# One-token modulation product: four partial sums over k instead of four column chunks, and four selection matmuls instead of one

## The edit

A matmul now covers a whole piece of 256 columns. The k-tiles are dealt round over the four 32-column strips of the array (k mod 4), so that each strip holds the sum of two k-tiles, and a unit has 16 matmuls of 256 columns where it had 32 of 128. ScalarE copies 128x512 instead of 128x128. The turn is four matmuls, each with a 128x128 block of the copy as stationary operand and `sel` (128x2) as moving one; `sel` has ones where the four strips hold the same vector, so that these matmuls also add the four partial sums. `sel` is made by four small VectorE instructions in the start, and TensorE waits for it ahead of its first unit. All units multiply each piece as it lands, and release it by itself.

```diff
--- before.py
+++ after.py
@@ -125,6 +125,7 @@
         vec = sb("vec", [P, NVEC])
         mats = sb("mats", [P, len(MATS), P])
         cond = sb("cond", [P, DT, 32])
+        sel = sb("sel", [P, 2])
         modv = sb("modv", [P, 2, 48, 2])
         gain = sb("gain", [P, 2, 2, 2, DT])
         eps = sb("eps", [P, 1])
@@ -708,38 +709,30 @@
 
 
 
-        def ada_chunks_pe(out, w, chunks):
-
-            for k in range(DT):
-                for q in chunks:
-                    m = nc.tensor.matmul(out[32 * q:32 * q + 32, 0:P], cond[:, k, :], w[q // 2][:, k, P * (q % 2):P * (q % 2) + P],
-                                         start=(k == 0), stop=(k == DT - 1))
-            return m
-
         def ada_pe(l, c, bank=None):
             out = take(("ada", l, c), bank)
-            keys = [(("ada", l, c), i) for i in range(2)]
-            if l == 0 and c in START_ADA:
-                for i, key in enumerate(keys):
-                    w = weights(key)
-                    ada_chunks_pe(out, {i: w}, (2 * i, 2 * i + 1)).then_inc(pe_done, mark("pe", ("ada", l, c), used(key)))
-            else:
-                w = [weights(key) for key in keys]
-                ada_chunks_pe(out, w, range(4)).then_inc(pe_done, mark("pe", ("ada", l, c), *[used(key) for key in keys]))
+            for i in range(2):
+                w = weights((("ada", l, c), i))
+                for k in range(DT):
+                    j = 32 * (k % 4)
+                    m = nc.tensor.matmul(out[j:j + 32, 256 * i:256 * i + 256], cond[:, k, :], w[:, k, :],
+                                         start=(k < 4), stop=(k >= DT - 4))
+                m.then_inc(pe_done, mark("pe", ("ada", l, c), used((("ada", l, c), i))))
 
         def ada_turn_pe(l, c, bank=None):
             nc.tensor.wait_ge(act_done, at(("ada_rows", l, c)))
             out = take(("ada_turned", l, c), bank)
-            picks = mat("ident").rearrange("p (q r) -> p q r", r=32)[:, :, 0:2]
-            nc.tensor.matmul(out[:, 0:8].rearrange("p (q s) -> p q s", s=2), ada_rows[:, c % 2, 0:P], picks,
-                             start=True, stop=True).then_inc(pe_done, mark("pe", ("ada_turned", l, c)))
+            for j in range(4):
+                m = nc.tensor.matmul(out[:, 2 * j:2 * j + 2], ada_rows[:, c % 2, 128 * j:128 * j + 128], sel[:, :],
+                                     start=True, stop=True)
+            m.then_inc(pe_done, mark("pe", ("ada_turned", l, c)))
 
         def ada_act(l, c):
             nc.scalar.wait_ge(pe_done, at(("ada", l, c)))
             order = [*START_ADA, *range(4, 12)] if l == 0 else range(12)
             if order.index(c) >= 2:
                 nc.scalar.wait_ge(pe_done, at(("ada_turned", l, order[order.index(c) - 2])))
-            nc.scalar.copy(ada_rows[:, c % 2, 0:P], bank_of(("ada", l, c))[:, 0:P]).then_inc(
+            nc.scalar.copy(ada_rows[:, c % 2, :], bank_of(("ada", l, c))).then_inc(
                 act_done, mark("act", ("ada_rows", l, c), ("free", ("ada", l, c))))
 
         def ada_dve(l, c):
@@ -936,6 +929,7 @@
         def start_pe():
             nc.tensor.wait_ge(consts_loaded, 32)
             nc.tensor.wait_ge(act_done, at(("cond",)))
+            nc.tensor.wait_ge(dve_done, at(("sel", 3)))
             ada_pe(0, 2)
             first_means_pe(norms["n0"][0])
             first_means_pe(norms["n0"][1])
@@ -949,6 +943,11 @@
             nc.vector.memset(gla_buf()["w1"][:, :, 16:32], 0.0).then_inc(dve_done, mark("dve", ("w1_gap",)))
             nc.vector.memset(cond[:, :, :], 0.0).then_inc(dve_done, mark("dve", ("cond0",)))
             nc.vector.wait_ge(consts_loaded, 32)
+            nc.vector.tensor_copy(sel[:, :], mat("ident")[:, 0:2]).then_inc(dve_done, mark("dve", ("sel", 0)))
+            for j in range(1, 4):
+                nc.vector.wait_ge(dve_done, at(("sel", j - 1)))
+                nc.vector.tensor_tensor(sel[:, :], sel[:, :], mat("ident")[:, 32 * j:32 * j + 2], ALU.add).then_inc(
+                    dve_done, mark("dve", ("sel", j)))
             ctx_part, main_part = norms["n0"]
             for key, src, sq, *_rest in (ctx_part, main_part):
                 for k in range(1, 6):
```

## What the kernel has to compute

```python
def ada_modulation(cond, w, b):
    m = jax.nn.silu(cond) @ w + b
    return jnp.split(m, 6, axis=-1)

for i in range(DEPTH):                      # DEPTH = 2, D_MODEL = 1024
    sh1, sc1, g1, sh2, sc2, g2 = ada_modulation(c, w_ada[i], b_ada[i])
    csh1, csc1, cg1, csh2, csc2, cg2 = ada_modulation(c_ctx, w_ada[i], b_ada[i])
    h = modulate(x, norm_mix[i], sh1, sc1)
    hc = modulate(xc, norm_mix[i], csh1, csc1)
    ...                                     # mixer, then a gated convolutional FFN
```

## Baseline

| | |
|---|---|
| median of 3 runs | 3965.21 us (3964.03 to 3968.45) |
| profiled execution, its own time | 3968.45 us |
| its span in the trace | 3966.7 us |
| TensorE (PE) busy | 3773.7 us, 95% |
| weight loads (PEld) busy | 2967.2 us, 75% |
| VectorE (DVE) busy | 2041.6 us, 51% |
| ScalarE (ACT) busy | 1425.4 us, 36% |
| mean granted TensorE clock | 0.986 |
| chain that ended last | PE 80%, DVE 8%, ACT 4% |

### One profiled run, no edit

The page is one execution under the profiler, slowest core; times in us unless marked ns, Lnnn a source line. Parts: engine busy times, 40 slices in busy tenths (PEclk is TensorE's granted clock), DMA queues, the critical chain, the costliest instruction groups (busy, mean ns, idle before and its releaser), DMA issues.

```text
span 3966.7 us, 49707 instructions
## 1 busy us (share of the span) xinstructions
PE 3773.7 (95%) x20226; PEld 2967.2 (75%) x20226; DVE 2041.6 (51%) x3190; ACT 1425.4 (36%) x2364; POOL 57.7 (1%) x115
## 2 busy tenths in 40 slices
PE   7998999999989899999999999899998999999999
PEld 6776788888855557887777677688877776877887
DVE  4553454454533326556785544543368765354434
ACT  4323332222344424333244453422233445443222
POOL 0000000000000000000010000000000000000000
PEclk9999999999999999999999999999999999999999
DMA  6321534233210012332322133233332222322331
GB/s 210 100 82 47 157 93 128 91 112 101 76 39 20 24 56 76 100 98 86 109 88 71 42 96 101 63 106 100 94 111 74 78 64 75 106 75 85 96 96 64
DMA packets 400240, 346.22 MB, mean 87 GB/s; under 512 B 11984, under 2 KB 367824, under 8 KB 399888
## 3 DMA queue, kind: packets, MB, share of 16 engines
q1 hardware_dynamic: 393056, 321.71, 26.7%
q0 software_dynamic: 6960, 21.34, 1.9%
HBM read 330.96 MB, written 2.10 MB: 84 GB/s over the span
## 4 chain that ended last, share of the span: by engine, by line
PE 80%; DVE 8%; ACT 4%; issue 2%; ACTq 0%; DVEq 0%
PE ps L452 53%; PE ps L463 4%; PE ps L465 3%; PE ps L464 3%; DVE WL L414 2%; PE ps L2374 1%; PE ps L2352 1%; ACT WH L406 1%; PE ps L1961 1%; PE ps L1974 1%; PE ps L689 1%; PE ps L690 1%; PE ps L691 1%; PE ps L620 1%; DVE arena_m L2625 1%
## 5 line engine op out<-in xcount | busy, mean ns | idle before, releaser
L414 DVE TENSOR_TENSOR WL<-ring,WH 128x2048 fp32r<-128x2048 f32 (+4 forms) x245 | 498.0, 2033 | 378.8 <-ACT WH L406 378.4
L406 ACT CAST WH<-ring 128x2048 fp32r<-128x2048 f32 (+4 forms) x245 | 415.5, 1696 | 395.2 <-PE ps L452 314.2
L452 PE MATMUL ps<-MH,WH 128*128 128x512 f32 (+1 forms) x1024 | 400.3, 391 | 8.1 <-DVE WL L414 8.1
L452 PE MATMUL ps<-ML,WH 128*128 128x512 f32 (+1 forms) x1024 | 399.7, 390 | 0.0
L452 PE MATMUL ps<-MH,WL 128*128 128x512 f32 (+1 forms) x1024 | 399.6, 390 | 0.0
L452 PE MATMUL ps<-IH,WH 128*128 128x512 f32 (+1 forms) x880 | 328.0, 373 | 7.0 <-DVE modv L748 3.2
L452 PE MATMUL ps<-IL,WH 128*128 128x512 f32 (+1 forms) x880 | 325.4, 370 | 0.0
L452 PE MATMUL ps<-IH,WL 128*128 128x512 f32 (+1 forms) x880 | 324.8, 369 | 0.0
L463 PE MATMUL ps<-MH,WH 128*128 128x512 f32 x768 | 321.6, 419 | 0.0
L465 PE MATMUL ps<-MH,WL 128*128 128x512 f32 x768 | 301.5, 393 | 0.0
L464 PE MATMUL ps<-ML,WH 128*128 128x512 f32 x768 | 300.1, 391 | 0.0
(11 more groups left out here) (338 smaller groups left out, 7016.4 us busy)
## 6 DMA issues: line engine op xcount, KB each, us to landing
ring<-in_w_in SPq DMA_DIRECT2D x62, 1024.0 KB, 5.1
ring<-in_w_ada SPq DMA_DIRECT2D x48, 1024.0 KB, 8.1
ring<-in_ffn_w_up SPq DMA_DIRECT2D x88, 512.0 KB, 5.2
ring<-in_w_gu SPq DMA_DIRECT2D x88, 512.0 KB, 5.2
ring<-in_ffn_w_down SPq DMA_DIRECT2D x28, 768.0 KB, 4.9
ring<-in_w_down SPq DMA_DIRECT2D x28, 768.0 KB, 4.4
ring<-in_gla_w_in SPq DMA_DIRECT2D x24, 512.0 KB, 3.9
arena_m<-arena_m POOLq DMA_DIRECT2D x72, 128.0 KB, 2.9
```

The source lines that it names most:

```text
L406: nc.scalar.copy(split_slot(key, WH), raw_slot(key)).then_inc(act_done, mark("act", ("rounded", k)))
L414: nc.vector.tensor_tensor(split_slot(key, WL), raw_slot(key), split_slot(key, WH).bitcast(F32), ALU.subtract).then_inc(dve_done, mark("dve ...
L452: m = nc.tensor.matmul(out, l, r, start=(i == 0), stop=(i == len(pairs) - 1))
```

## Forecast, written ahead of the run

Where the change acts, TensorE was taken to set the end. Turns +7.9 us in the FFN and +5.3 in the mixer, less 1.5 for waits and 2 at the start, gave +9.7: 3975 us, between 3967 and 3983.

## Measured

Change in run time: +0.56%.

The change took 3988.86 us (median of 4, 3985.57 to 3990.62) against 3964.62 us for the kernel before: ratio 1.0056, 95% interval 1.0042 to 1.0069. That is 24 us slower, where 3975 us was forecast, in a range of 3967 to 3983 us.

What follows compares the result with a forecast made beforehand.

Steps and rivals of the forecast that it cites:

- the price of a turn: FFN and mixer turns: six more records at 0.11 us each, +0.66 us a turn.
- The alternative reading: All 20 turns: 0.06 us a record, +0.36 us a turn, total 3968.4 us; within 0.2% had chance 0.36.
- The 1.5 us taken off for turns that fall into waits: FFN and mixer turns: 1.5 us off their +7.9 and +5.3 us, leaving +11.7 us.
- the products: Units on the FFN chain: same columns over the same four strips, about 1.9 us again; halved weight loads overlap.
- the FFN: First FFN: 12 turns, each +0.66 us on TensorE's chain of waits, +7.9 us.
- the gain at the start: Start: four strips shorten the first unit by about 3 us; squares, longer copy and turns take part back, -2 us.
- no term for the clock: Whole kernel: the sum had terms for turns, waits and the start, and none for the granted clock.
- the terms outside the start: FFN turns +7.9 us and mixer turns +5.3 us, less 1.5 us for waits: +11.7 us.

## Afterwards

### Why the prediction was wrong

**The main cause.** The change made each turn four matmuls instead of one, and the turns account for about 18 of the 24 us: with this alone the kernel before took 3981.8 us (+18.1), and the change with one matmul a turn took 3968.9 us (+5.3). Of the 18 us about 12 are direct. In the FFN each of 12 turns stood 0.79 us on the chain of waits where it stood 0.12, +8.0 us. In the mixer a pair of turns took 1.71 to 1.78 us where it took 0.60 to 0.71, +4.2 us for eight. The other 6 us go with the granted clock behind the thin matmuls: with the same matmuls moving 128 columns instead of 2, at the same length, the kernel took 3974.5 us (+11.8), 7.3 us less, and its trace has 10.3 us at 1.2 GHz between 52 and 320 us where the thin ones have 27.1. Over the timed executions of the two the loss by the clock is 48.4 against 55.7 us.

**Right: the price of a turn.** The prediction took 0.11 us for each further record, a weight load of 128x128 with hardly any moving data, +0.66 us a turn. The trace after shows +0.67 us in the FFN. The alternative reading, 0.06 us a record, was refuted. That the load sets the length fits too: records that move 128 columns instead of 2 take the same 1.71 us for a pair of turns, with the weight loads busy all of it. The 1.5 us taken off for turns that fall into waits also came near: the mixer's turns cost 4.2 us where 5.3 less 1.5 was put.

**Right: the products.** The prediction took a unit of 16 wide matmuls to be as long as one of 32 narrow ones. In the FFN it stood 1.86 us on the chain against 1.88; half as many weight loads won nothing.

**Right in size: the FFN.** With the form of the change in the first FFN only the kernel took 3970.5 us, +6.9 us for 12 units; the prediction had +7.9.

**Wrong: the gain at the start.** The prediction took 2 us off, since four strips of the array instead of two shorten the first unit by about 3 us. Its products did take 2.5 us less (3.87 against 6.34), but between them TensorE now waited 0.97 us for the second piece of weights, so the unit ended only 1.35 us earlier. The records up to there are long ones, 1.94 us for 16 where 1.07 is seen later, and the means behind it now ran partly at that pace, 5.04 us against 4.14. The longer copy and turns used up the rest: VectorE's scaling started 0.13 us earlier, not 2. Then TensorE was busy only 1.10 us between 37 and 41 us, waiting for the last piece of weights, and the granted clock fell to 1.2 GHz. The first product of the mixer's gates began at 44.56 us instead of 42.41. With the form of the change in the start only the kernel took 3973.7 us, +10.1 us. With the products of the start done twice, the clock there stayed at 2.4 GHz and the start ended 2.5 us earlier, yet the kernel still took 3972.0 us. So the fall of the clock in the start is shown, but taking it away gave back only 1.7 us. By (1 - granted clock) x time, 8.1 of the 10.1 us go with the clock of the whole execution, more than the fall in the start can cost (5.1 us for 10.2 us at half the clock); the rest of it would be low clock in later code that this kernel does not change, though both figures are good to 2 us only. With the doubled products it is 2.3 of 8.7 us. What brings the later loss, and the 6 us that do not go with the clock there, is open. Inside the whole change the start cost less: with the change everywhere but there the kernel took 3985.2 us, 2 to 4 us less than with all of it.

**Wrong: no term for the clock.** This is the step that failed. The prediction summed TensorE's records at the length that they had, and held that a turn costs what it stands on the chain; it put nothing for what the turns do to the granted clock, and so to the unchanged work behind them. With the change everywhere but in the start the kernel took 21.8 us more, where the terms outside the start added up to 11.7. In the mixer the turns come in pairs behind other short work; behind such a pair the clock fell to 1.2 GHz although the trace had TensorE busy 5.00 of 5.00 us. The change has 20.4 us of low clock between 52 and 320 us, where the kernel before has 10.2. Over whole executions the clock cost 63.3 us against 51.5, by (1 - granted clock) x time: 11.8 us of the 24, beside 12 us that do not go with it, about what the longer turns cost directly. The Trainium skill, in "TensorE: Matmul & The Clock Gate", section "What's actually happening", says that a hardware monitor sets the clock by how busy TensorE has been. The start agrees with this: TensorE stood idle from 37.30 to 40.20 us, and the clock fell at 38.5. In the mixer the busy share of the trace was full ahead of the fall, so the share does not show it coming; what differed between the run with the fall and the run without was the columns that six of each eight records moved.

**What stays open.** The places do not add up: the start alone costs 10 us, the mixer alone about 20 (one execution of five took only 10), the FFN alone 7, all three together 24. A long thin pair is not always followed by a fall either, in 11 of 16 cases within 2.1 us. Later falls of the clock, in code that none of the kernels changed, come and go with small shifts: from 1060 to 2000 us the traces have between 34 and 51 us at 1.2 GHz. This fits falls that depend on where work lies in time, but no run isolates it.

### What to carry to other kernels

Count what a reduction form adds in instructions with a full weight load each: a record that moves 2 columns took 0.11 us here, as long as one that moves 128, and four matmuls in place of one cost 0.67 us a turn in the FFN and about 0.5 in the mixer. Then ask what the granted clock does: in this kernel it fell behind thin matmuls and in a longer wait, and the loss fell on the unchanged work behind. Where TensorE sets the end and the saving is a few tenths of a per cent, read the granted clock in the stretches around the change beside the busy time, and do not add up places measured alone.

### What the runs showed that was not expected

- The clock fell at a full busy share. Two turns of eight thin records each, 1.71 us in all, end with TensorE busy 5.00 of 5.00 us, and the clock is at 0.62 of full speed over the next 5 us. With 128 columns in six of each eight records, in the same 1.71 us, it stays at 1.00.
- More work can end sooner: in the start the doubled products (64 records a unit instead of 32) ended the gates' first product 2.5 us earlier than the single ones, and the clock did not fall.
- At 18 us, with TensorE's first work, 16 records take 1.94 us where they take 1.07 later, while the trace has a granted clock of 1.00 for that stretch. At 40 us, where the granted clock is 0.50, they take 1.93 us. So at the very start of this kernel the length of the records tells more than the clock shown.
